# Dense products of three blocks dealt out between the levels of a triangular inverse

### What is the reference?

```python
h = rmsnorm(x, norm_mix_g[l])
proj = h @ w_in[l]                       # 256 x 1024 @ 1024 x 4864
u_a, v_a, q_b, k_b, v_b, r_c, k_c, v_c = jnp.split(proj, split_at, axis=-1)
y_a = chunked_spatial_gating(jax.nn.gelu(u_a), jax.nn.gelu(v_a), ...)
y_b = dilated_attention_branch(q_b, k_b, v_b, ...)
...
def step(state, inp):                    # the recurrence, 8 heads, 256 steps
    r_t, w_t, k_t, v_t, kk_t, a_t = inp
    sa = jnp.einsum('bhvk,bhk->bhv', state, -kk_t)
    state = state * w_t[:, :, None, :] + sa[..., None] * (kk_t * a_t)[:, :, None, :] + v_t[..., None] * k_t[:, :, None, :]
    return state, jnp.einsum('bhvk,bhk->bhv', state, r_t)
...
y = (y - mu) * lax.rsqrt(var + RWKV_GN_EPS)      # a norm per head, over its 64 values
gates = jax.nn.sigmoid(h @ w_gate[l] + b_gate[l])
```

### Which lines change?

The three blocks (48 units) are one list. Each chunk takes 22 units of it: 12 ahead of the levels as before, one in each of the six levels between N*X and the products with Y, and four behind them. Four units are left for the run after the chunks, where 16 stood. ScalarE evacuates the first block in chunk 0 after the copy of Y of level 4, the second in chunk 1 ahead of the levels, and the last where it did before; GpSimd makes one piece more ahead of chunk 1's levels.

```diff
+CHUNK_UNITS = 22
@@ GpSimd
-                    p1 = blocks[split + c][2]
+                    p1 = blocks[split][2] + 4 * c
                     lo(layer, p1)
+                    if c:
+                        lo(layer, p1 + 1)
...
-                    for p in range(p1 + 1, p1 + 4):
+                    for p in range(p1 + 1 + c, p1 + 4 + c):
                         lo(layer, p)
-                for p in range(p1 + 4, blocks[-1][2]):
+                for p in range(p1 + 5, blocks[-1][2]):
@@ TensorE
+            def chunk_units(layer, u0, u1):
+                for u in range(u0, u1):
+                    blk = BLOCK_ORDER["rest"][CHUNK_BLOCKS[0] + u // 16]
+                    n, p0, p1 = PLAN.blocks[layer][blk]
+                    j, t, i = u // 4 % 4, u // 2 % 2, u % 2
+                    p, c = p0 + j, 2 * j + i
+                    if u % 4 == 0:
+                        ex = PLAN.experts[layer]
+                        pe.wait_ge(lo_p, ex["lo_p"] - (ex["pieces"] - 1 - p))
+                    if c == 0:
+                        open_bank(t)
+                    out = PS[:, t, 0:n]
+                    h_, l_ = wh[:, p % HL, i * n:(i + 1) * n], wl[:, p % HL, i * n:(i + 1) * n]
+                    xh, xl = hTh[:, c, t * P:(t + 1) * P], hTl[:, c, t * P:(t + 1) * P]
+                    pe.matmul(out, xh, h_, start=(c == 0), stop=False)
+                    pe.matmul(out, xh, l_, start=False, stop=False)
+                    mm = pe.matmul(out, xl, h_, start=False, stop=(c == KC - 1))
+                    if i and t:
+                        mm.then_inc(piece_used, 1)
+                    if c == KC - 1:
+                        if t:
+                            jobs[t] += 1
+                        else:
+                            close_bank(t, mm)
...
-                    dense_piece(layer, rest[CHUNK_BLOCKS[c]], 0)
-                    dense_piece(layer, rest[CHUNK_BLOCKS[c]], 1, tiles=(0,))
+                    u0 = CHUNK_UNITS * c
+                    chunk_units(layer, u0, u0 + 6)
...
-                            dense_piece(layer, rest[CHUNK_BLOCKS[c]], 1, tiles=(1,))
-                    dense_piece(layer, rest[CHUNK_BLOCKS[c]], 2)
+                            chunk_units(layer, u0 + 6, u0 + 8)
+                    chunk_units(layer, u0 + 8, u0 + 12)
...
                             close_bank(b, mm)
+                        chunk_units(layer, u0 + 11 + k, u0 + 12 + k)
                         for h in range(2):
                             pe.wait_ge(y_ready, (g * (LEVELS - 1) + k - 1) * 2 + h + 1)
...
-                    dense_piece(layer, rest[CHUNK_BLOCKS[c]], 3, tiles=(0,))
+                    chunk_units(layer, u0 + 18, u0 + 20)
...
-                    dense_piece(layer, rest[CHUNK_BLOCKS[c]], 3, tiles=(1,))
+                    chunk_units(layer, u0 + 20, u0 + 22)
...
-                dense(layer, rest[-1])
+                chunk_units(layer, NT * CHUNK_UNITS, 48)
                 dense(layer, gates[0], bias=0)
@@ ScalarE
-                    p0 = blocks[3 + CHUNK_BLOCKS[c]][1]
-                    hi_upto(layer, p0 + HL + 3)
+                    p0 = blocks[3 + CHUNK_BLOCKS[0]][1]
+                    hi_upto(layer, p0 + HL * (c + 1) + 3)
+                    if c:
+                        rest_evac(CHUNK_BLOCKS[1], ahead=False)
+                        hi_upto(layer, p0 + 3 * HL)
                     for k in range(1, LEVELS):
...
+                        if c == 0 and k == 4:
+                            rest_evac(CHUNK_BLOCKS[0], ahead=False)
                     evac(2, tmp[0], signal=r_ready)
                     evac(3, tmp[1], signal=sa_ready, scale=-1.0)
-                    rest_evac(CHUNK_BLOCKS[c], ahead=False)
-                    hi_upto(layer, p0 + 2 * HL)
-                hi_upto(layer, p0 + 2 * HL + 1)
+                    hi_upto(layer, p0 + 3 * HL + 2 if c else p0 + 2 * HL)
                 group_deviation(g)
                 rest_evac(len(REST) - 1)
```

### Where does the old version spend its time?

How to read it: one execution, slowest core, us unless ns; L and a number is a source line. 1 busy time by engine, 2 the same in 40 slices (tenths; PEclk the granted TensorE clock), 3 DMA queues, 4 the chain that set the end, 5 groups by cost and what they waited for, 6 DMA issues and landing times.

```text
span 1437.2 us, 22983 instructions
## 1 busy us (share of the span) xinstructions
PE 1351.9 (94%) x8268; PEld 1078.5 (75%) x8268; DVE 947.6 (66%) x1394; ACT 842.1 (59%) x1034; POOL 448.4 (31%) x198
## 2 busy tenths in 40 slices
PE   6999989999989999999799989999999899999996
PEld 4667878777868787878665768787678687878785
DVE  6285555332379999999771855653314799999997
ACT  5443226554568878777654432265545687887775
POOL 5446455438600000000063464554386000000000
PEclk9999999999999999999999999999999999999999
DMA  9426213224849999999643161133257499999992
GB/s 312 141 73 201 82 32 125 90 86 150 288 147 375 367 381 323 383 328 364 215 134 132 44 208 61 32 125 103 75 171 268 163 385 330 372 325 386 323 373 104
DMA packets 149194, 308.30 MB, mean 215 GB/s; under 512 B 15572, under 2 KB 20924, under 8 KB 148976
## 3 DMA queue, kind: packets, MB, share of 16 engines
q1 hardware_dynamic: 147408, 300.83, 59.6%
q0 software_dynamic: 1696, 6.29, 1.3%
HBM read 303.42 MB, written 3.67 MB: 214 GB/s over the span
## 4 chain that ended last, share of the span: by engine, by line
PE 77%; DVE 8%; ACT 4%; POOL 4%; issue 3%; DMA 1%; SPq 1%; DVEq 0%; PEldq 0%; ACTq 0%; PEld 0%
PE PS L1292 11%; PE PS L1294 11%; PE PS L1293 11%; PE PS L818 8%; PE PS L820 8%; PE PS L819 8%; POOL wl L720 3%; PE PS L985 3%; DVE arena L1747 3%; PE PS L779 2%; PE PS L855 2%; DMA ring<-in_w_in 1%; PE PS L1074 1%; ACT wh L1418 1%; PE PS L964 1%
## 5 line engine op out<-in xcount | busy, mean ns | idle before, releaser
L720 POOL TENSOR_TENSOR wl<-ring,wh 128x1024 fp32r<-128x1024 f32 x160 | 386.4, 2427 | 362.0 <-ACT wh L1418 361.7
L1418 ACT ACTIVATE wh<-ring 128x1024 fp32r<-128x1024 f32 x160 | 168.7, 1059 | 197.4 <-PE PS L820 168.3
L2172 DVE TENSOR_TENSOR wl<-proj,wh 128x1024 fp32r<-128x1024 f32 x192 | 228.3, 1221 | 32.9 <-ACT wh L1619 28.0
L818 PE MATMUL PS<-wh,hTh 128*128 128x512 f32 (+1 forms) x576 | 233.6, 406 | 13.6 <-POOL wl L720 7.2
L2172 DVE TENSOR_TENSOR wl<-ring,wh 128x1024 fp32r<-128x1024 f32 x192 | 231.1, 1221 | 19.2 <-ACT wh L1619 15.8
L1619 ACT ACTIVATE wh<-ring 128x1024 fp32r<-128x1024 f32 x192 | 202.3, 1061 | 64.7 <-PE PS L1294 64.7
L1619 ACT ACTIVATE wh<-proj 128x1024 fp32r<-128x1024 f32 x192 | 199.6, 1059 | 48.9 <-PE PS L1294 41.6
L820 PE MATMUL PS<-wh,hTl 128*128 128x512 f32 (+1 forms) x576 | 223.5, 388 | 0.0
L819 PE MATMUL PS<-wl,hTh 128*128 128x512 f32 (+1 forms) x576 | 223.1, 387 | 0.0
L1292 PE MATMUL PS<-wh,hTh 128*128 128x512 f32 x512 | 203.6, 398 | 3.2 <-DVE wl L2172 2.9
L1294 PE MATMUL PS<-wh,hTl 128*128 128x512 f32 x512 | 199.8, 390 | 0.0
(11 more groups left out here) (281 smaller groups left out, 2061.1 us busy)
## 6 DMA issues: line engine op xcount, KB each, us to landing
proj<-in_expert_w_up SPq DMA_DIRECT2D x56, 1024.0 KB, 7.5
ring<-in_expert_w_gate SPq DMA_DIRECT2D x48, 1024.0 KB, 7.7
ring<-in_expert_w_down SPq DMA_DIRECT2D x40, 1024.0 KB, 7.4
ring<-in_w_in SPq DMA_DIRECT2D x36, 1024.0 KB, 5.1
ring<-in_w_gate SPq DMA_DIRECT2D x24, 1024.0 KB, 5.2
proj<-in_expert_w_down SPq DMA_DIRECT2D x24, 1024.0 KB, 7.9
proj<-in_expert_w_gate SPq DMA_DIRECT2D x16, 1024.0 KB, 7.6
ring<-in_w_out SPq DMA_DIRECT2D x8, 1024.0 KB, 5.1
```

What stands on the lines that cost most here:

```text
L720: pool.tensor_tensor(wl[:, p % HL, :], ring[:, slot, i * PIECE:(i + 1) * PIECE], wh[:, p % HL, :].bitcast(F32), ALU.subtract).then_inc(lo_ ...
L818: pe.matmul(out, xh, h_[:, i, :], start=(c == 0), stop=False)
L1418: act.activation(wh[:, p % HL, :], ring[:, slot, i * PIECE:(i + 1) * PIECE], ACT.Copy)\
L2172: return dve.tensor_tensor(pieces_of(wl[:, w, :], q), raw_piece(ex_, i, q), pieces_of(wh[:, w, :].bitcast(F32), q), ALU.subtract)
```

### How fast was the old version?

| what | value |
|---|---|
| time, median of 3 | 1438.47 us (1437.98 to 1441.13) |
| time of the profiled execution | 1438.99 us |
| its span | 1437.2 us |
| granted TensorE clock, mean | 0.986 |
| PE busy | 1351.9 us, 94% |
| DVE, ACT, POOL busy | 66%, 59%, 31% |
| chain that ended last | PE 77%, DVE 8%, ACT 4%, POOL 4%, issue 3% |
| copy of a piece to `wh`, ScalarE (L1418) | 1059 ns mean |
| a piece of `wl`, GpSimd (L720) | 2427 ns mean |
| dense products of 512 columns in an unbroken run | start 0.23 us apart |

### Faster or slower?

New time over old: 1.0072, so slower.

The changed kernel takes 1450.93 us (median of 6, 1447.87 to 1452.91), the kernel before 1439.51 us in the same comparison. The ratio is 1.0072, with a 95% interval of 1.0046 to 1.0099: slower by some 11 us (0.7%), about twice the forecast. The prediction started from 1438.5 us, a median of three; the median of six is 1.0 us above it.

What follows compares the result with a forecast made beforehand. The prediction took TensorE to bound this stretch: 1438.5 us, plus 8 us for the longer wait behind chunk 1 in two layers, minus 2 us gained in the levels, gave 1444.5 us, range 1440.0 to 1448.0 us.

Steps and rivals of the forecast that it cites:

- the wait for bank 0: Behind chunk 1, before the first gate block: 7.3 us chain, 2.7 us of units, TensorE stands about 4.6 us.
- that the wait costs only its own length: Behind chunk 1: 4 us more per layer, 8 us in all, with no term for slower products after the wait.
- 0.1 us from each of 24 levels: Inside the levels: a unit covers the 0.27 us hole, less the excursion's cost; some 2 us gained in all.
- an excursion into dense products and back: In each level: going from small products into dense ones costs about 0.08 us, the way back estimated as much again.
- The gain of 2 us: All 24 levels together: about 0.1 us gained in each, subtracted from the forecast time.
- nothing behind the wait has slack to take it back: Behind chunk 1's wait: the 4 us more in each layer, 8 us in all, stays in the kernel's time.
- The rival of the prediction: Levels give back 0.35 us each, 8.4 us over 24, cancelling the wait: 1438.1 us; chances 0.08 faster, 0.14 same.

### Why the prediction held in direction and missed the size

**The main cause.** The changed kernel is 11.4 us slower because 12 units per layer, 8.2 us of TensorE's work, were taken from behind the second chunk, where they covered a chain of VectorE and ScalarE (sums of the norm, square root, a copy, a table load, the evacuation that frees PSUM bank 0), and put into levels of the triangular inverse that gained nothing from them. TensorE now stands 4.11 us instead of 0.54 us ahead of the first gate block, 3.6 us per layer, and then runs that block's first products at the lower clock: 2.5 us in layer 0 and 1.6 us in layer 1. 7.2 and 4.1 us make 11.3 us. (The two profiled executions differ by 13.9 us; the other 2.6 us lie elsewhere, and that the change causes them is not shown.) Four kernels bear on it. With ScalarE no longer waiting for the norm's sum, whose square root is then left out, the changed kernel took 1444.52 us instead of 1450.93 us, while the kernel before gained nothing from the same edit (1440.89 us); what the changed kernel still loses in this part stands at a new wait of 1.98 us per layer ahead of the second gate block, and behind it. With 16 useless products in each of the two waits it took 1448.06 us. And with the six units of a chunk run in one go behind the levels the time was 1450.99 us, the same as with one in each level.

**Right: the wait for bank 0.** The prediction counted 7.3 us from the chunk's last product to the evacuation of bank 0 and 2.7 us of units to cover them: a wait of 4.6 us, 4 us more in each layer. The first gate product starts 7.29 us behind the start of the chunk's last products and 7.10 us behind the start of the first unit that follows them, the wait is 4.11 us, and that is 3.6 us more per layer. Most of what the chain was shorter by is VectorE's: 3.1 us to the end of its second sum, not 3.3 us. The method, to add the rows of the chain from the event that starts it and subtract the work left to cover it, gave 8 us in all against 7.2 us.

**Wrong: that the wait costs only its own length.** This is the step that failed, and it alone puts the time outside the range (1444.5 + 4.1 = 1448.6 us). The prediction had dense products 0.23 us apart everywhere and put nothing for what comes behind the wait. The trace has them 0.43 us apart, 12 in a row in layer 0, at a granted clock of 0.50, where the kernel before has 1.00 for the same products: 4.1 us in two layers. With 16 products that nobody needs put into each wait, the gate block started as late as before, yet the clock stayed at 1.00 in both layers, the gate blocks with what stands ahead of them took 4.1 us less in the trace, and the kernel with more work took 1448.06 us, 2.9 us less. The profile before had the warning: its mean granted clock was 0.986, not 1, so TensorE ran some stretches of that kernel at the lower level already.

**Wrong in size: 0.1 us from each of 24 levels.** The prediction had a unit fill the 0.27 us in which TensorE's weight loads wait for the copy of Y in a level. That wait was real, and it closed. But a level with a unit takes 3.84 us and one without 3.15 us, in all levels but one, so the unit costs 0.69 us for its 0.68 us of products. The prediction put an excursion into dense products and back at 0.16 us; in the trace it takes 0.34 us from the first dense product to the second and 0.32 us from the third to the small ones, against 0.23 us in a run. So the excursion took all of the 0.27 us and 0.01 us more, about 0.28 us, of which the starts of the products show 0.20 us (0.11 going in, 0.09 coming back). The gain of 2 us was 0: the levels and what is left of the two chunks took 80.61 us before and 88.62 us after in layer 0, 79.96 and 88.28 us in layer 1, with 8.2 us of units added. The Trainium skill, "TensorEngine Tiling (Array Packing)", Key Properties, says that changing the tiling mode drains TensorE. The trace agrees so far as it shows a gap at each change between 64x64 and 128x128; but the first dense product behind 128x128 products of 64 columns has a gap of 0.31 us too (164.62 to 164.93 us before the change), so the mode alone need not be what costs, and no run here separated the two.

**Right, but not the whole: nothing behind the wait has slack to take it back.** The loss did stay. But the prediction saw one wait, and there is a second one behind it. With the evacuation put ahead of the square root, the wait at the first gate block was gone and one of 1.98 us stood at the second, in the changed kernel (1446.01 us) and in the kernel before (1446.96 us) alike. TensorE waits at whichever end of that chain its cover no longer reaches.

The rival of the prediction, levels that give back 0.35 us each and cancel the wait, is refuted by the level of 3.84 us, 0.69 us more than before for 0.68 us of products, and by the kernel with the units behind the levels, which was no slower.

### What carries over to other kernels?

Before moving work into a hole, ask what it covers where it stands: here the 8.2 us of dense products that went had helped to hide a chain of 7.3 us, and the holes they went to cost as much to enter as they held. Count for a new wait of TensorE of some microseconds its length, and allow for the products behind it at the lower clock; here that was 3.6 us and 1.6 to 2.5 us more in each layer. And when a wait is removed by a reorder, run the same reorder on the kernel before: alone, the 1446 us of the swapped kernel looked like a cost of the units, and the pair showed that it was the swap's.

### What did the runs show of the hardware?

TensorE's clock after a wait is not the same each time. Behind 4.1 us without a product it was at 0.50 from the first product on in layer 0; in layer 1 it was still at 1.00 through the wait and fell about 1 us after the products had begun. Behind a wait of 1.98 us, with ScalarE not waiting for the sum, products were 0.43 us apart in layer 0 (granted clock 0.66 over the next 5 us) and 0.23 us apart in layer 1. Behind one and the same wait of 2.93 us in layer 1 the granted clock stayed at 1.00 in the kernel before and was 0.53 over 3.6 us in the changed one. So a wait cost from nothing (1.98 us in layer 1, 2.93 us in the kernel before) to 2.5 us (4.11 us, layer 0) more than its length, and its length alone does not say which. Sixteen products without any use, in a wait of 4.1 us, kept the clock at 1.00 both times and made the kernel 2.9 us faster.
